# Moving u and the convolution's output between SBUF tiles in pieces, with ScalarE issuing the output's moves

### What is the reference?

```python
h = rmsnorm(x, g_mix)
z = einsum('btd,dc->btc', h, w_in)               # 1024 -> 5*512
b_gate, c_gate, v, glu_val, glu_gate = split(z, 5)
conv_a, new_a = causal_dwconv(c_gate * v, hist_a, conv_a_w)      # 3 taps
y_a = b_gate * conv_a
u_b = glu_val * sigmoid(glu_gate)
conv_b, new_b = causal_dwconv(u_b, hist_b, conv_b_w)             # 31 taps
y_b = silu(layernorm(conv_b + conv_b_bias, ln_b_g, ln_b_b))
x = x + einsum('btc,cd->btd', concat([y_a, y_b]), w_out)
h2 = rmsnorm(x, g_ffn)
x = x + einsum('btf,fd->btd', silu(h2 @ w_gate) * (h2 @ w_up), w_down)
y = rmsnorm(x, g_final)
```

### What does the change do?

u goes from `ust` to `U4` by 16 transfers a slab (4 phases times 4 quarters, 32 partitions each), from SBUF to SBUF, issued by SyncE as soon as each block is there; `ust` now has the 8 history columns in front of each phase, kept in `uth`. The sampled part of u goes from `us32` to `usm` by 16 more transfers a slab in group 2. The convolution's output goes from `cvo` to `cbT` by 4 transfers a quarter (8 in group 2, with `cvos`), issued by ScalarE behind that quarter's eviction. The layout of a quarter's partitions is now phase-major, with mask, taps and bias laid out for it, and the mask is [128, 32]. `us32` has four buffers for two. x and y lie in DRAM block by block, so that each partition's row of a load or store is contiguous. `acc` shares the memory of `cvp`. The statistics for the second norm are asked for two column blocks later on TensorE (three on ScalarE), VectorE's scaling of h follows from the fifth block on, and GpSimd builds two quarters of the convolution's weights for three slabs where it built one.

```diff
         cw = [cw2[:, 0], cw2[:, 1], cw_free[:, 0], cw_free[:, 1]]
         U4 = sb("U4", [128, NU4, 4, HIST + 128 + NSEQ_S * SCOL], F32R)
-        ust = sb("ust", [128, NUS, TGMAX], F32R)
-        us32 = sb("us32", [128, 2, 128])
+        ust = sb("ust", [128, NUS, P, HIST + NMAX], F32R)
+        uth = sb("uth", [128, 4, P, HIST], F32R)
+        us32 = sb("us32", [128, 4, 128])
         usm = sb("usm", [128, 4, 128])
         cvo = sb("cvo", [128, 2, 4, NMAX], F32R)
...
-        acc = sb("acc", [128, NB, 384])
+
+        acc = cvp[:, :, :].rearrange("c p n -> c (p n)")[:, 0:TGMAX].rearrange("c (b n) -> c b n", b=NB)
...
                         unit(slab_out(g, dc // 2), dc % 2, 8, yfT, g, "out", (g, dc), bi, "x_out", y, free=(dc % 2 == 1 and bi == NB - 1))
-                        if dc == 0 and bi:
+                        if dc == 2 and bi:
                             stat(g, "n2", 0)
...
                 if g or j >= 2:
-                    w.wait_ge(*after("v_st", *((g, j - 2) if j >= 2 else (g - 1, j + 2))))
+                    w.wait_ge(*after("cb_in", *((g, j - 2) if j >= 2 else (g - 1, j + 2))))
...
                     e.activation(cvo[:, j % 2, q, 0:N], ps[:, k, 0:N], AF.Identity, bias=bias, scale=1.0).then_inc(
                         sem["conv_out"], hit("conv_out", ("convout", g, j, q)))
+
+                    w.wait_ge(*after("convout", g, j, q))
+                    name = "cb_in%d" % j
+                    for p in range(P):
+                        ends = [("cb_in", g, j)] if (p, q) == (P - 1, 3) else []
+                        if Ts:
+                            e.dma_start(out=cbT[32 * q:32 * q + 32, j, P * N:P * N + 128].rearrange("c (k p s) -> c p k s", k=2, p=P)[:, p].bitcast(F32),
+                                        in_=cvos[32 * p:32 * p + 32, j % 2, q, :].rearrange("c (k s) -> c k s", k=2).bitcast(F32)).then_inc(sem[name], hit(name, by=16))
+                        e.dma_start(out=cbT[32 * q:32 * q + 32, j, p * N:(p + 1) * N].bitcast(F32),
+                                    in_=cvo[32 * p:32 * p + 32, j % 2, q, 0:N].bitcast(F32)).then_inc(sem[name], hit(name, *ends, by=16))
 
...
                     for dc in range(8):
-                        if bi == 1 and dc == 0:
+                        if bi == 1 and dc == 3:
                             root(g, "n2", 0, bcr)
                         square(g, "n2", dc, bi)
...
                 n0, n1 = GROUPS[g][3][bi]
+                f0, f1 = phases(g, bi)
                 Tp = P * N
-                npr = min(n1, Tp) - n0
+                npr = (f1 - f0) * N
+                before = u_before(g, j)
+                if before is not None:
+                    w.wait_ge(*after("u4_in", *before))
+                    if before[0] == NG - 1:
+                        w.wait_ge(*after("nbp_out", before[1]))
+                slot = ust[:, u_slot(g, j), :, :]
+                if bi == 0:
+                    w.wait_ge(*after(*(("usave", g - 1, j) if g else ("u0",))))
+                    e.tensor_copy(slot[:, :, 0:HIST], uth[:, j, :, :]).then_inc(sem["uhist_done"], hit("uhist_done", ("uhist", g, j)))
                 w.wait_ge(*after("sig", g, j, bi))
                 w.wait_ge(*after("val", g, j, bi))
-                before = u_before(g, j)
-                if before is not None:
-                    w.wait_ge(*after("u_st", *before))
-                    if before[0] == NG - 1:
-                        w.wait_ge(*after("nbp_out", before[1]))
                 k, t = bank_of["val", g, j, bi], tmp_of["sig", g, j, bi]
                 ends = [("u", g, j, bi)] + ([("val_free", g, j, bi)] if n1 <= Tp else [])
-                e.tensor_tensor(ust[:, u_slot(g, j), n0:n0 + npr], ps[:, k, 0:npr], tmp[:, t, 0:npr], ALU.mult).then_inc(
+                e.tensor_tensor(slot[:, f0:f1, HIST:HIST + N], ps[:, k, 0:npr].rearrange("c (p n) -> c p n", n=N),
+                                tmp[:, t, 0:npr].rearrange("c (p n) -> c p n", n=N), ALU.mult).then_inc(
                     sem["u_done"], hit("u_done", *ends))
                 if n1 > Tp:
                     s0 = Tp - n0
-                    if j >= 2:
-                        w.wait_ge(*after("us_st", g, j - 2))
-                    e.tensor_tensor(us32[:, j % 2, :].rearrange("c (p k s) -> c k p s", p=P, k=2),
+                    e.tensor_tensor(us32[:, j, :].rearrange("c (p k s) -> c k p s", p=P, k=2),
                                     ps[:, k, s0:s0 + 128].rearrange("c (k p s) -> c k p s", p=P, k=2),
                                     tmp[:, t, s0:s0 + 128].rearrange("c (k p s) -> c k p s", p=P, k=2), ALU.mult).then_inc(
                         sem["us_done"], hit("us_done", ("us", g, j), ("val_free", g, j, bi)))
+                if bi == NB - 1 and g < NG - 1:
+                    w.wait_ge(*after("u", g, j, bi))
+                    w.wait_ge(*after("uhist", g, j))
+                    e.tensor_copy(uth[:, j, :, :], slot[:, :, N:N + HIST]).then_inc(sem["usave_done"], hit("usave_done", ("usave", g, j)))
 
...
                         for cj in range(1, 4):
-                            for q in range(3):
+                            for q in range(2):
                                 build_conv_weights(g, cj, q)
                             if Ts and cj == 1:
...
                     add_out(g, dc, 1)
-                    if dc:
-                        apply_h(g, "n2", 0, dc - 1)
-                apply_h(g, "n2", 0, 7)
+                    if dc >= 4:
+                        for kc in range(2 * (dc - 4), 2 * (dc - 3)):
+                            apply_h(g, "n2", 0, kc)
                 for dc in range(8):
...
-            place = mask[:, :].rearrange("r (c p) -> r c p", p=P).unsqueeze(1).broadcast_to([128, NM, 32, P])
-            taps = wc[:, 4 * j + q, :, :].unsqueeze(2).broadcast_to([128, NM, 32, P])
+            out = cw[q].rearrange("r m (p c) -> r m p c", p=P)
+            place = mask[:, :].unsqueeze(1).unsqueeze(1).broadcast_to([128, NM, P, 32])
+            taps = wc[:, 4 * j + q, :, :].unsqueeze(3).broadcast_to([128, NM, P, 32])
             return out, place, taps
 
         def store_block(e, g, bi, d0, d1, name, event):
 
...
+            def move_u(g, j, bi):
+
+                N, Ts = GROUPS[g][1:3]
+                f0, f1 = phases(g, bi)
+                name = "u4_in%d" % u4_slot(g, j)
+                before = u4_before(g, j)
+                if before is not None:
+                    w.wait_ge(*after("conv", *before, 3))
+                w.wait_ge(*after("u", g, j, bi))
+                w.wait_ge(*after("uhist", g, j))
+                for p in range(f0, f1):
+                    for q in range(4):
+                        ends = [("u4_in", g, j)] if (p, q) == (P - 1, 3) else []
+                        e.dma_start(out=U4[32 * p:32 * p + 32, u4_slot(g, j), q, 0:HIST + N].bitcast(F32),
+                                    in_=ust[32 * q:32 * q + 32, u_slot(g, j), p, 0:HIST + N].bitcast(F32)).then_inc(sem[name], hit(name, *ends, by=16))
+                if Ts and bi == NB - 1:
                     e.dma_start(out=nbp_o.rearrange("c (j p n) -> c j p n", j=4, p=P)[:, j],
-                                in_=ust[:, u_slot(g, j), 0:P * N].rearrange("c (p n) -> c p n", n=N)[:, :, N - 8:N].bitcast(F32)).then_inc(
-                        sem["nbp_out"], hit("nbp_out", ("nbp_out", j), by=16))
-                if Ts:
+                                in_=ust[:, u_slot(g, j), :, N:N + HIST].bitcast(F32)).then_inc(
+                        sem["nbp_out%d" % j], hit("nbp_out%d" % j, ("nbp_out", j), by=16))
+                    w.wait_ge(*after("us", g, j))
+                    name = "usm_in%d" % j
+                    for p in range(P):
+                        for q in range(4):
+                            ends = [("usm_in", g, j)] if (p, q) == (P - 1, 3) else []
+                            e.dma_start(out=usm[32 * p:32 * p + 32, j, 32 * q:32 * q + 32],
+                                        in_=us32[32 * q:32 * q + 32, j, 32 * p:32 * p + 32]).then_inc(sem[name], hit(name, *ends, by=16))
                     name = "us_st%d" % j
-                    w.wait_ge(*after("us", g, j))
-                    e.dma_start(out=us_o[j].rearrange("(c p) x -> c (p x)", p=P), in_=us32[:, j % 2, :]).then_inc(
+                    e.dma_start(out=us_o[:, 128 * j:128 * j + 128], in_=us32[:, j, :]).then_inc(
                         sem[name], hit(name, ("us_st", g, j), by=16))
 
...
-            def store_v(g, j):
-                n0g, N, Ts = GROUPS[g][0:3]
-                name = "v_st%d" % (j % 2)
-                w.wait_ge(*after("convout", g, j, 3))
-                ends = [] if Ts else [("v_st", g, j)]
-                e.dma_start(out=V_d[j].rearrange("(q r) n -> r q n", r=128)[:, :, n0g:n0g + N], in_=cvo[:, j % 2, :, 0:N].bitcast(F32)).then_inc(
-                    sem[name], hit(name, *ends, by=16))
-                if Ts:
```

(108 more changed lines are left out.)

56 lines of the change are left out of this document (8 added, 48 removed).

### Where does the old version spend its time?

One profiled execution on the slowest core, in us unless ns is written; L12 is line 12 of the kernel. 1 busy time (PEld: TensorE's weight loads), 2 busy tenths in 40 slices (PEclk: granted clock), 3 DMA queues, 4 the chain that ended last, 5 costly groups with the idle time before them and its releaser, 6 DMA issues.

```text
span 929.6 us, 14762 instructions; the slowest of 8 cores (908.7 to 929.6 us)
## 1 busy us (share of the span) xinstructions
PE 847.6 (91%) x5040; PEld 833.2 (90%) x5040; DVE 414.8 (45%) x701; ACT 250.6 (27%) x509; POOL 211.9 (23%) x275
## 2 busy tenths in 40 slices
PE   3978988999999999898999999999679879999994
PEld 1768888999999999797999999999669879999994
DVE  1428586222221588857611222256576762232224
ACT  3212353110132332235311013233113541101122
POOL 1102124101141350303310114136012141111132
PEclk9978998999999999899899999999789999999998
DMA  9385765555755579588565575458965857577664
GB/s 242 98 277 176 207 229 181 181 176 170 223 190 185 156 220 293 181 229 269 181 213 167 157 246 192 153 160 246 260 165 134 286 172 236 185 208 268 214 196 133
DMA packets 78120, 187.22 MB, mean 201 GB/s; under 512 B 15952, under 2 KB 57552, under 8 KB 64336
## 3 DMA queue, kind: packets, MB, share of 16 engines
q0 software_dynamic: 25008, 149.17, 50.5%
q1 hardware_dynamic: 51408, 35.79, 13.7%
q10 hardware_dynamic: 1632, 1.31, 0.4%
HBM read 168.29 MB, written 18.68 MB: 201 GB/s over the span
## 4 chain that ended last, share of the span: by engine, by line
PE 78%; DMA 9%; DVE 6%; issue 3%; ACT 1%; SPq 1%; POOL 1%; DVEq 0%; ACTq 0%; POOLq 0%
PE ps L326 72%; PE ps L344 4%; DMA U_d<-ust 2%; DMA us_out<-us 2%; DMA wsl<-w 2%; DMA X<-xpT 1%; DVE hT L598 1%; DMA yfT<-VS_d 1%; DVE X L746 1%; DVE cw L618 1%; PE ps L316 1%; DVE X L605 1%; DMA usm<-us_out 1%; DVE yfT L618 1%; PE ps L357 1%
## 5 line engine op out<-in xcount | busy, mean ns | idle before, releaser
L326 PE MATMUL ps<-hT,wsl 128*128 128x384 f32 (+1 forms) x3072 | 522.1, 329 | 22.6 <-DVE us L640 9.0
L326 PEld LDWEIGHTS ps<-hT,wsl 128*128 128x128 f32 x3072 | 512.1, 190 | 29.3 <-issue 29.3
L326 PE MATMUL ps<-yfT,wsl 128*128 128x384 f32 (+1 forms) x1440 | 244.8, 331 | 1.3 <-DMA wsl<-w 0.8
L326 PEld LDWEIGHTS ps<-yfT,wsl 128*128 128x128 f32 x1440 | 243.1, 193 | 1.9 <-issue 1.9
L754 DVE TENSOR_TENSOR yfT<-ps,tmp 128x384 fp32r<-128x384 f32 (+1 forms) x132 | 70.6, 535 | 261.1 <-PE ps L326 261.0
L571 ACT ACTIVATE tmp<-ps 128x384 f32<-128x384 f32 (+1 forms) x132 | 62.3, 474 | 347.6 <-PE ps L326 345.7
L867 POOL DMA_DIRECT2D wsl<-w x107 | 58.4, 546 | 424.4 <-PE ps L326 411.8
L443 ACT ACTIVATE sq<-X 128x384 fp32r<-128x384 f32 (+1 forms) x144 | 70.4, 502 | 112.5 <-DVE X L760 59.2
L760 DVE TENSOR_TENSOR X<-X,ps 128x384 f32<-128x384 f32 x96 | 50.2, 529 | 93.2 <-PE ps L326 93.2
L598 DVE SCALAR_TENSOR_TENSOR hT<-X,par,bcr 128x384 fp32r<-128x384 f32 (+1 forms) x96 | 79.4, 867 | 24.3 <-ACT bcr L466 24.3
L900 POOL TENSOR_TENSOR acc<-acc,sq 128x384 f32<-128x384 f32 (+1 forms) x64 | 61.6, 971 | 26.8 <-ACT sq L443 25.7
(11 more groups left out here) (52 smaller groups left out, 336.4 us busy)
## 6 DMA issues: line engine op xcount, KB each, us to landing
wsl<-w POOLq DMA_DIRECT2D x107, 1024.0 KB, 6.3
wsl<-wd POOLq DMA_DIRECT2D x48, 704.0 KB, 5.1
X<-xpT SPq DMA_DIRECT2D x8, 768.0 KB, 17.1
ypT<-X SPq DMA_DIRECT2D x8, 768.0 KB, 9.7
U_d<-ust SPq DMA_DIRECT2D x8, 384.0 KB, 8.0
V_d<-cvo SPq DMA_DIRECT2D x8, 384.0 KB, 3.1
yfT<-V_d SPq DMA_DIRECT2D x8, 384.0 KB, 5.3
U<-U_d SPq DMA_DIRECT2D x4, 400.0 KB, 10.0
```

Source lines behind the costliest of these rows:

```text
L326: mm = e.matmul(ps[:, k, 0:n1 - n0], wsl[:, n % NSLOT, (kc * mw + m) * 128:(kc * mw + m + 1) * 128], src[:, kc, n0:n1], start=(kc == 0), s ...
```

### What were the times without the change?

| | |
|---|---|
| time, median of 3 runs | 929.59 us (918.57 to 1002.25) |
| the profiled execution | 931.14 us, span of its slowest core 929.6 us |
| spans of the 8 cores | 908.7 to 929.6 us, granted clock 0.962 to 0.975 |
| PE busy | 847.6 us, 91% |
| DVE, ACT, POOL busy | 45%, 27%, 23% |
| DMA | 187.22 MB, 201 GB/s over the span |
| idle of PE in 30 to 110 us (group 0's glu and convolution) | 80.00 - 66.38 us |
| idle of PE in 650 to 720 us (group 2's) | 70.00 - 54.30 us |

### What happened to the run time?

Change in run time: +14.7%.

The changed kernel took 1060.17 us (median of 4 runs, 1059.29 to 1060.36) against 927.13 us (median of 4, 918.57 to 1002.25). The ratio is 1.1468, 95% interval [1.1383, 1.1554]; it leaves out the run of 1002.25 us, in which the chip was in a slower state. All eight cores lost alike (1044.1 to 1057.7 us, where they had taken 908.7 to 929.6).

A forecast was written before the change was run, and what follows sets the result against it. The prediction took TensorE to bound the kernel, busy nine tenths of the span. Stalls of 12 us (groups 0 and 1) and 47 us (group 2), less 28 us of waits, gave +31 us: 960 us, range 900 to 1000.

The forecast's parts named there:

- ScalarE pays between evictions: Convolution: four issues behind each eviction make a ScalarE quarter 2.2 us; eight with two evictions in group 2, 4.8 us.
- An issue costs 0.42 us, 0.56 us for the samples: Issuing queues: each transfer holds its queue 0.36 us, 0.50 us with the samples' short rows, plus some 0.06 us.
- the price does not fall to 0.1 us with the 32 rows: Issuing queues: the opposing case had cheaper issues, no stalls and about 900 us; faster by over 2% was given 0.25.
- 12 us in groups 0 and 1, 47 us in group 2: Convolution: TensorE stalls on ScalarE near 6 us in each of groups 0 and 1, near 47 us in group 2.
- 50 - (22 + 7.5): Convolution, groups 0 and 1: stall as ScalarE's 16 quarters, forecast at 35 us, less TensorE's 22 and 7.5 us.
- The 7.5 us for 48 matmuls: Convolution: TensorE can run three more pairs of units on free banks before needing ScalarE's copy of c, 7.5 us.
- SyncE issues 34 pieces a slab, about 14 us, which roughly keeps pace: Group 2, movement of u and its samples: SyncE's issues take about 14 us a slab, with no loss added.
- 28 us of waits go: TensorE's waits for the sample product (9.0 us), u product (6.7 us) and about half the statistics (12 us) go.
- 15.7 of the 28 us: TensorE's waits for the sample product, 9.0 us, and the u product, 6.7 us, were both to go.

### Why the direction was right and the size wrong

**The main cause.** The change replaces a few wide transfers by hundreds of small ones, and each holds the queue that issues it for about 0.6 us whatever it carries (on ScalarE 615 ns median for 24 or 16 KB, 638 ns for 4 KB; on SyncE 591 ns). The profile shows both queues in the chain: ScalarE's 14% and SyncE's 7% of the span, the transfers themselves 2%. With all pieces the kernel took 1060.17 us, 1.147 times the time before. With ScalarE's pieces taken out and the output through DRAM it took 996.34 us (1.083 times); with those of u taken out 1033.34 us (1.123); with both out 946.72 us (1.028). So, set against the kernel with both out and in points of the time before, ScalarE's pieces alone cost 9.5, those of u alone 5.5, and both together 11.9 of the 14.7. The two overlap: once ScalarE's pieces are there, those of u add 2.4.

**"ScalarE pays between evictions."** The forecast was that four or eight issues behind each eviction make ScalarE slower than TensorE's matmuls in the convolution. Right: TensorE waited 46.2 us for banks not evicted, and when the pieces of u were taken out this rose to 67.5 us.

**"An issue costs 0.42 us, 0.56 us for the samples."** This is the term that was mis-sized first. The forecast took the cheapest rows of the trace before, 0.36 us for a store to DRAM; the same timeline had rows of 0.52 to 0.61 us for other transfers. An issue took 0.62 to 0.64 us, 0.04 us of gap beside it. A quarter took 3.1 us for 2.2 in the first two groups, so 16 took 50 us for 35; in group 2 it was 6.1 us for 4.8, so 98 us for 77. When ScalarE sent the same 32-row pieces to DRAM instead, the median was 0.44 us, but single issues ran from 0.31 to 1.49 us. That the price does not fall to 0.1 us with the 32 rows was right.

**"12 us in groups 0 and 1, 47 us in group 2."** This was the forecast of the time that TensorE loses to ScalarE's issues, 6 + 6 + 47 = 59 us. The table has the length of each group in us, as the median of the eight cores of one execution (in the last row of four cores, whose granted clock was 0.96 or more). Group 0 is counted from the start of the span to its long run of feed-forward matmuls, each later group from the run before to its own:

| kernel | group 0 | group 1 | group 2 |
|---|---|---|---|
| before | 149.1 | 298.6 | 298.5 |
| as changed | 175.0 | 322.8 | 387.4 |
| ScalarE's pieces out, output through DRAM | 159.8 | 303.7 | 358.7 |
| pieces of u out, u through DRAM | 167.1 | 323.6 | 368.0 |
| both through DRAM | 150.7 | 305.5 | 315.7 |
| both, and the order and weight builds of before | 147.3 | 299.5 | 313.8 |

With ScalarE's pieces as the only ones the groups took 16, 18 and 52 us more than with none, 87 us in all. So the wait and its place were right and the size was not, by 28 us. Nearly all of that lies in groups 0 and 1. There the measured issue gives an estimate of 50 - (22 + 7.5), some 20 us a group, for the 6 forecast. In group 2 the forecast of 47 us was near, although the same sum with the measured 98 us would give 68. (The 7.5 us for 48 matmuls is a little low for groups 0 and 1: 792 of them took 137.29 us in the trace before, so 48 take 8.3.)

**"SyncE issues 34 pieces a slab, about 14 us, which roughly keeps pace."** This step failed. The forecast had priced SyncE at nothing. It took 22 to 24 us from slab to slab in group 2. VectorE, which works in order, does nothing else until the sampled u has landed: it stood 18.5 and 18.3 us for two slabs, and TensorE 21.7 and 16.0 us behind it. When ScalarE's pieces were taken out, these two waits stayed (22.0 and 16.2 us), so they are SyncE's own; when those of u were taken out, 9.6 us was left of the two. TensorE's wait for the convolution's weights, which VectorE builds as well, moved with them: 27.3 us as changed, 29.1 us without ScalarE's pieces, 12.3 us without those of u. By the table, u's pieces alone made group 2 43 us longer than with none. On top of ScalarE's they added 8, -1 and 19 us, so 26 us where the forecast had 0. Whether VectorE could have placed the sampled u later and hidden part of this was not tried.

**"28 us of waits go."** This step failed by the most. With both movements through DRAM and all else as changed, the kernel was still 2.8% slower than before (946.72 us for the 919.71 us measured beside it), where 3% faster was forecast. For 15.7 of the 28 us the forecast took two single waits, for the sample product and for the u slot, from the slowest core of one execution; on each of the seven other cores the two together were 0 to 3.9 us. Six of those had a wait of 6.5 to 9.4 us for a short-convolution product in their place, and with both movements through DRAM that one was still 10.5 us. The sample product's went in the changed kernel, and the wait for the landed samples took its place; the u slot's became 10.3 us, since a slot is now held until its 16 pieces have landed. The statistics' waits fell from 25.2 to 17.2 us, but those for h, which the later statistics delay, rose from 4.7 to 13.3 us.

By the table, the kernel with both through DRAM is 2, 7 and 17 us longer than before in its three groups. With the old order and the old share of weight builds put back as well, group 1 is again within 1 us of before. (Group 0 differs by 10 us from core to core, and each row is one execution, so its few us say little.) So in group 1 the new order and GpSimd's added builds cost some 6 us and gained nothing; these two were not parted. In group 2 they made 2 us, and 15 us stay. How those divide among the more numerous loads of the DRAM variant, the layout and the sample buffers is open. If they are the variant's own, they count to the price of the pieces and not here.

**The sum.** The forecast was 59 + 0 - 28 = +31 us. The table gives 87 + 26 + 26 = +139 us, where the two medians differ by 133. All three errors went the same way, so none hid another.

**What was left out: the clock.** The mean granted clock was 0.962 to 0.975 on the eight cores before and 0.910 to 0.921 after. Where TensorE was starved most, 743 to 846 us, it was 0.65:

```profile
743.00:846.00 103.00, 41.05 (x188) 37.31 (x186) 16.89 (x24) 8.92 (x33) 14.01 (x8) 0.65 0.19 44
```

(stretch; busy us and instructions of PE, PEld, DVE, ACT and POOL; granted clock; DMA share; GB/s.) So for part of it TensorE ran at the lower of its two levels, 1.2 GHz. It goes with ScalarE's pieces above all. The same 5040 matmuls were busy for 847.6 us before, 881.4 us as changed, 881.1 us with the pieces of u out, 855.6 us with ScalarE's out and 852.9 us with both out. In this stretch TensorE was busy for 41.05 of 103.00 us and waited for ScalarE anyway, so part of the longer matmuls costs nothing. What the rest costs was not measured apart; it is contained in the times of the pieces above. The DMA share of 0.19 in the same row also shows that no bandwidth was short.

**A rival that fell: ScalarE is the wrong engine to issue.** The same pieces of the output issued by SyncE took 1082.46 us (1.177 times), because TensorE then waited 47.2 us for the last of them at the layer norm. So freeing ScalarE does not help when the same issues go to the queue that already has those of u. Whether a third engine's queue would have carried them was not tried.

The Trainium skill, in SBUF — State Buffer, "The DMA setup-cost knee", says that a transfer pays about 2 us that does not scale with bytes, of which the setup part, sequencer and descriptor generation, is about 50 ns plus a few hundred ns. The traces here agree in kind: ScalarE's pieces of 24 or 16 KB landed 2.0 us after their issue (median), and the queue was held for 0.44 us to DRAM and 0.62 us between SBUF tiles. The Trainium skill, in DMA: Bandwidth & Descriptors, "Rules for kernel authors", advises one 128-partition transfer over two to disjoint halves of the partitions, because the two serialize. The runs here point the same way for another reason, the issues: 946.72 us without the pieces and 1060.17 us with them.

### What carries over to other kernels?

Before cutting a transfer into pieces, multiply their number by the price of an issue (take the dearest comparable row of the trace, not the cheapest) and set it against the stage in which they must go out; here 32 pieces for a slab's output in group 2 held ScalarE's queue some 20 us, where a slab's store and load through DRAM had landed in 2.4 and 3.8 us (medians in group 2 of the kernel before; those of the samples 3.5 and 4.2 us). An engine that both evicts PSUM and issues transfers passes each issue on to TensorE, and a queue that only issues is no better once a stage waits for its last piece. When an order is changed to shorten one wait, look at the next wait behind it. Before a single long wait is counted as a gain, see whether the other cores have it too.

### What did the hardware show that I had not expected?

By the medians an issue of the same 32 rows cost 0.18 us more when its target was SBUF and not DRAM (615 to 638 against 443 ns, of 64 or 192 issues). In the rows read it stayed mostly within 0.61 to 0.67 us between SBUF tiles and varied from 0.31 to over 1 us to DRAM. Why, these runs do not show.

While GpSimd built convolution weights, two small operations of VectorE took about as long as a build (2.26 us, half of 4.52). In the kernel with both movements through DRAM, timelines of VectorE and of GpSimd:

```profile
373.32 0.61 DVE L700 SCALAR_TENSOR_TENSOR yfT<-cvp,par,yfT 128x384 fp32r<-128x384 f32 x1
373.85 2.52 DVE L703 SCALAR_TENSOR_TENSOR yfT<-cvp,par,yfT 128x384 fp32r<-128x384 f32 x1
376.29 2.08 DVE L705 COPY cvh<-cvp 128x2 f32<-128x2 f32 x1
...
373.83 4.52 POOL L878 TENSOR_TENSOR yfT<-maskt,wct 128x1152 fp32r<-128x1152 f32 x2 [2.08 <-PE ps L345]
```

A copy of two elements a partition took 2.08 us, 0.16 us elsewhere, and a product of 0.61 us took 2.52 us, both inside GpSimd's two builds. The Trainium skill, in SBUF — State Buffer, "A bandwidth-pool intuition that's wrong (but worth ruling out)", says that GpSimd and a VectorE operation in a two-port mode do not run at the same time: "one fully blocks". These rows look like that, though no run here shows which ports the two operations used. So giving GpSimd a second quarter's weights can take time from VectorE as well. In the run with one quarter again TensorE's waits for weights came to 12.1 us (8.2 + 3.9), against 17.7 us (15.8 + 1.9); its four times spread too far to put a price on it.
